# Forget-gate logits as four-tile fp32 steps inside the first channel stage, with the query units moved ahead

## The diff under test

The logits are taken from the raw x unit in plain fp32 with the norm's gain folded into the weights (`wf_g`), two 128-row chunks times two halves of the tokens on four 32-column tiles of one bank. Step 0 and step 1 stand after channel step 1, each later step one channel step ahead of its x unit. The request that reuses an x slot also waits for that unit's logit step. The query units of stage A are 15 instead of 12, the last six of them behind channel step 7; stage B has 17 own units instead of 20. Positions of work in `after` move with the units.

```diff
-OWN_A = shares([("Q", i) for i in range(12)], (0, 1, 1, 1, 2, 2, 2, 3))
-OWN_B = shares([("Q", i) for i in range(12, 16)] + [("ZL", i) for i in range(16)], (3, 3, 3, 2, 2, 2, 2, 3))
+OWN_A = shares([("Q", i) for i in range(15)], (0, 1, 1, 1, 2, 2, 2, 6))
+OWN_B = shares([("Q", 15)] + [("ZL", i) for i in range(16)], (2, 3, 2, 2, 2, 2, 2, 2))
...
                     if UNITS[BEFORE[n]][0] == "x":
 
                         sp.wait_ge(sq_made, 2 * UNITS[BEFORE[n]][1] + 2)
+                        sp.wait_ge(f_stepped, UNITS[BEFORE[n]][1] + 1)
...
+            def f_step(s):
+
+                n = AT["x", s]
+                pe.wait_ge(raw_loaded[SLOT[n]], 16 * LOADS[n])
+                for kk in range(2):
+                    for half in range(2):
+                        c = 2 * kk + half
+                        at = kk * S + half * S // 2
+                        mm = nc.tensor.matmul(bank[32 * c:32 * c + NH, 7, 0:S // 2], wf_g[:, 2 * s + kk, :],
+                                              raw(n)[:, at:at + S // 2], start=s == 0, stop=s == 7)
+                mm.then_inc(f_stepped, 1)
...
+                if s == 1:
+                    pe.wait_ge(wf_ready, 1)
+                    f_step(0)
+                    f_step(1)
...
                 for _, i in OWN_A[s]:
                     own_step("Q", i, 4)
-
-
-            pe.wait_ge(own_var, 1)
-            pe.wait_ge(wf_ready, 1)
-            for k in range(KC):
-                nc.tensor.matmul(bank[0:2 * NH, 7, :], wf_hl[:, k, :], xT_hi[:, k, :], start=k == 0, stop=False)
-                mm = nc.tensor.matmul(bank[0:2 * NH, 7, :], wf_hl[:, k, :], xT_lo[:, k, :], start=False,
-                                      stop=k == KC - 1)
-            mm.then_inc(f_done, 1)
+                if 1 <= s < 7:
+                    f_step(s + 1)
...
-                        mm = nc.tensor.matmul(bank[:, 6, t * NH:(t + 1) * NH], f_rows[:, t * P:(t + 1) * P],
-                                              fold_f[:], start=True, stop=True)
+                        mm = nc.tensor.matmul(bank[:, 6, t * NH:(t + 1) * NH], f_rows[:, (t % 2) * P:(t % 2 + 1) * P],
+                                              fold_f[:, t // 2, :], start=True, stop=True)
...
-                if n == 10:
-                    dve.wait_ge(wf_hi_ready, 1)
-                    nc.vector.tensor_tensor(wf_hl[:, :, NH:2 * NH], wf_raw[:], wf_hl[:, :, 0:NH].bitcast(F32),
-                                            ALU.subtract).then_inc(wf_ready, 1)
+                if n == AT["own", 0] + 1:
+                    dve.wait_ge(wf_loaded, 16)
+                    nc.vector.tensor_tensor(wf_g[:], wf_raw[:],
+                                            param[:, V_G:V_G + KC].unsqueeze(2).broadcast_to([P, KC, NH]), ALU.mult
+                                            ).then_inc(wf_ready, 1)
...
                 if (kind, i) == ("XB", 0):
-                    dve.wait_ge(f_done, 1)
-                    nc.vector.tensor_tensor(f_rows[:], bank[0:2 * NH, 7, :], rstd_x[0:2 * NH, :], ALU.mult
-                                            ).then_inc(f_copied, 1)
-                    convolve((0, 1), (3,))
+                    dve.wait_ge(f_stepped, 8)
+                    dve.wait_ge(consts_made, 1)
+                    for half in range(2):
+                        nc.vector.tensor_tensor(fold_f[:, half, :], ident[:, 32 * half:32 * half + NH],
+                                                ident[:, 32 * half + 2 * 32:32 * half + 2 * 32 + NH], ALU.add)
+                    for c in range(4):
+                        rows, tokens = slice(32 * c, 32 * c + NH), slice((c % 2) * S // 2, (c % 2 + 1) * S // 2)
+                        ins = nc.vector.tensor_tensor(f_rows[rows, :], bank[rows, 7, 0:S // 2], rstd_x[rows, tokens],
+                                                      ALU.mult)
+                    ins.then_inc(f_copied, 1)
```

More of the change, by code:

```diff
@@ L248, in hybrid_layer @@
         pair = own("pair", [P, P])
-        fold_f = own("fold_f", [2 * NH, NH])
+        fold_f = own("fold_f", [P, 2, NH])
         head_of_row = own("head_of_row", [NH, P])
@@ L252, in hybrid_layer @@
         wf_raw = own("wf_raw", [P, KC, NH])
-        wf_hl = own("wf_hl", [P, KC, 2 * NH], F32R)
-        f_rows = own("f_rows", [2 * NH, S])
+        wf_g = own("wf_g", [P, KC, NH])
+        f_rows = own("f_rows", [P, S // 2])
         neg_c = own("neg_c", [NH, S])
@@ L286, in hybrid_layer @@
         own_gained, own_summed = sem("own_gained"), sem("own_summed")
-        wf_hi_ready, wf_ready = sem("wf_hi_ready"), sem("wf_ready")
+        wf_ready, f_stepped = sem("wf_ready"), sem("f_stepped")
         own_squared, own_var, own_std, own_rstd = (sem(f"own_{s}") for s in ("squared", "var", "std", "rstd"))
@@ L298, in hybrid_layer @@
         q_copied, q_turned, q_ready = (sem(s) for s in ("q_copied", "q_turned", "q_ready"))
-        f_done, f_copied, f_turned, sp_neg, sp_exp, sp_ready, sp_turned, c_ready, bias_done, bias_copied = (
-            sem(s) for s in ("f_done", "f_copied", "f_turned", "sp_neg", "sp_exp", "sp_ready", "sp_turned",
+        f_copied, f_turned, sp_neg, sp_exp, sp_ready, sp_turned, c_ready, bias_done, bias_copied = (
+            sem(s) for s in ("f_copied", "f_turned", "sp_neg", "sp_exp", "sp_ready", "sp_turned",
                              "c_ready", "bias_done", "bias_copied"))
@@ L357, in by_rows @@
             return tile.rearrange("p (g b) o -> p b g o", g=2)
-        GATES_A = [("ZL", 1), ("XB", 2), ("XB", 3), ("ZL", 6)]
-        DECAYS_A = [("ZL", 6), ("XB", 4), ("ZL", 7), ("ZL", 8)]
+        GATES_A = [("ZL", 3), ("XB", 2), ("XB", 3), ("ZL", 7)]
+        DECAYS_A = [("ZL", 7), ("XB", 4), ("ZL", 8), ("ZL", 9)]
         GATES_B = (GROUP, GROUP + 1, GROUP + 2, GROUP + 3)
@@ L480, in _ @@
                     pe.wait_ge(own_squared, 1)
-                    nc.tensor.matmul(bank[:, 7, 0:2], pair[:], rstd_own[:].broadcast_to([P, 2]), start=True, stop=True
+                    nc.tensor.matmul(bank[:, 5, 0:2], pair[:], rstd_own[:].broadcast_to([P, 2]), start=True, stop=True
                                      ).then_inc(own_summed, 1)
@@ L776, in early @@
             def early(n):
-                if n == 7:
-                    act.wait_ge(wf_loaded, 16)
-                    activate(wf_hl[:, :, 0:NH], wf_raw[:], ACT.Copy).then_inc(wf_hi_ready, 1)
                 if n == 9:
@@ L875, in after @@
                     u_hi(0)
-                if (kind, i) == ("ZL", 7):
+                if (kind, i) == ("ZL", 8):
                     act.wait_ge(q_turned, 1)
                     activate(by_rows(q_all[:]), turned(7), ACT.Copy).then_inc(q_ready, 1)
-                if (kind, i) == ("Q", 15):
+                if (kind, i) == ("ZL", 1):
                     act.wait_ge(sp_neg, 1)
@@ L889, in after @@
                     decays(DECAYS_A.index((kind, i)))
-                if (kind, i) == ("ZL", 9):
+                if (kind, i) == ("ZL", 10):
                     for t in range(GROUP):
@@ L1005, in _ @@
             nc.gpsimd.memset(pair[:], 0.0)
-            nc.gpsimd.memset(fold_f[:], 0.0)
+            nc.gpsimd.memset(f_rows[:], 0.0)
             nc.gpsimd.memset(head_of_row[:], 1.0)
@@ L1022, in _ @@
             diagonal(pair[:], P, 0).then_inc(pool_step, 1)
-            diagonal(fold_f[:], NH, 0).then_inc(pool_step, 1)
             nc.gpsimd.affine_select(out=head_of_row[:], in_=head_of_row[:], compare_op=ALU.is_ge, fill=0.0, base=0,
                                     pattern=[[1, P]], channel_multiplier=-RUN).then_inc(pool_step, 1)
-            pool.wait_ge(pool_step, 3)
+            pool.wait_ge(pool_step, 2)
             diagonal(pair[:], P, -OWN).then_inc(pool_step, 1)
-            diagonal(fold_f[:], NH, -NH)
             nc.gpsimd.affine_select(out=head_of_row[:], in_=head_of_row[:], compare_op=ALU.is_ge, fill=0.0,
                                     base=RUN - 1, pattern=[[-1, P]], channel_multiplier=RUN).then_inc(pool_step, 1)
-            pool.wait_ge(pool_step, 5)
+            pool.wait_ge(pool_step, 4)
             diagonal(pair[:], P, OWN).then_inc(consts_made, 1)
@@ L1093, in after @@
                     square_decay(i - 2)
-                if (kind, i) == ("ZL", 9):
+                if (kind, i) == ("ZL", 10):
                     for t in range(GROUP):
                         drive(t)
-                if (kind, i) == ("ZL", 11):
+                if (kind, i) == ("ZL", 12):
                     for t in range(GROUP):
@@ L1119, in after @@
                     nc.gpsimd.tensor_tensor(y[:, 0, :], y[:, 0, :], gain_out[:, 0, :], ALU.mult).then_inc(y_gained, 1)
-            for n in range(AT["Q", 11] + 1, len(UNITS) + AHEAD):
+            for n in range(AT["Q", 14] + 1, len(UNITS) + AHEAD):
                 after(*UNITS[n - AHEAD])
@@ L1183, in early @@
                                             ).then_inc(own_gained, 1)
-                if n == 10:
-                    dve.wait_ge(wf_hi_ready, 1)
```

(28 more changed lines are left out.)

## The computation

```python
h = _rmsnorm(x, norm_g[l])
proj = jnp.einsum('bsd,dn->bsn', h, w_in[l])
q, k, v, f_logit, z_attn, x_lru, z_lru = jnp.split(proj, SPLITS, axis=-1)
log_f = jax.nn.log_sigmoid((f_logit + b_f[l]).astype(jnp.float32))
...
c = jnp.cumsum(log_f, axis=1).transpose(0, 2, 1)
```

## Where the time went without the edit

| | before |
|---|---|
| median of 3 runs | 321.43 us (321.35 to 322.22) |
| the profiled execution, its time | 321.81 us |
| its span on the slowest core | 320.1 us |
| TensorE busy | 296.4 us (93%) |
| VectorE busy | 165.4 us (52%) |
| ScalarE busy | 131.9 us (41%) |
| share of TensorE in the chain that ended last | 84% |
| fp32r matmul 128*128, 512 columns (L414 to L416), mean of a record | 394 to 406 ns |
| own-token matmul 128*64, 512 columns (L446), mean of a record | 601 ns |
| split of a weight unit, ScalarE (L739) / VectorE (L1149), mean | 1004 / 1664 ns |
| x unit: request to landing, median | 7.7 us |

### Profiler output for the unedited kernel

The page is one execution under the profiler, slowest core; times in us unless marked ns, Lnnn a source line. Parts: engine busy times, 40 slices in busy tenths (PEclk is TensorE's granted clock), DMA queues, the critical chain, the costliest instruction groups (busy, mean ns, idle before and its releaser), DMA issues.

```text
span 320.1 us, 4359 instructions; the slowest of 8 cores (315.6 to 320.1 us)
## 1 busy us (share of the span) xinstructions
PE 296.4 (93%) x1700; PEld 200.8 (63%) x1700; DVE 165.4 (52%) x199; ACT 131.9 (41%) x208; POOL 119.1 (37%) x93
## 2 busy tenths in 40 slices
PE   0689999999999989999979999999999999999991
PEld 0566666654677656656457767777835888888331
DVE  0799967637942810798368324357477412210202
ACT  1634422126107348712644567562436643432102
POOL 5799998500353336794023612268000000000010
PEclk9999999999999999999979999999999999999996
DMA  5998857888277464666899957869699999999922
GB/s 89 360 294 310 272 200 262 284 239 266 74 256 262 80 195 187 201 199 199 283 294 349 303 137 205 278 214 328 206 297 269 361 334 307 316 336 330 335 101 66
DMA packets 23539, 79.04 MB, mean 247 GB/s; under 512 B 2784, under 2 KB 2912, under 8 KB 23520
## 3 DMA queue, kind: packets, MB, share of 16 engines
q1 hardware_dynamic: 22768, 77.34, 75.4%
q10 hardware_dynamic: 752, 1.43, 2.1%
HBM read 78.24 MB, written 0.52 MB: 246 GB/s over the span
## 4 chain that ended last, share of the span: by engine, by line
PE 84%; DVE 8%; DMA 3%; ACT 2%; issue 1%; SPq 0%; ACTq 0%
PE bank L414 14%; PE bank L416 12%; PE bank L415 12%; PE bank L446 12%; PE bank L693 9%; PE bank L682 5%; PE bank L556 4%; PE bank L595 3%; PE bank L596 3%; PE bank L593 3%; DMA raw_ring<-in_x 3%; PE bank L568 2%; DVE xT_lo L1141 2%; DVE w_hl_ring L1149 1%; PE bank L490 1%; DVE h_own L1272 1%
## 5 line engine op out<-in xcount | busy, mean ns | idle before, releaser
L414 PE MATMUL bank<-xT_hi,w_hl_ring 128*128 128x512 f32 x128 | 52.0, 406 | 13.0 <-DVE w_hl_ring L1167 11.1
L415 PE MATMUL bank<-xT_lo,w_hl_ring 128*128 128x512 f32 x128 | 50.5, 394 | 0.0
L416 PE MATMUL bank<-xT_hi,w_hl_ring 128*128 128x512 f32 x128 | 50.4, 394 | 0.0
L1055 POOL TENSOR_TENSOR u_hl<-u,u_hl 128x512 fp32r<-128x512 f32 x8 | 16.7, 2090 | 68.8 <-ACT u_hl L739 68.8
L414 PEld LDWEIGHTS bank<-xT_hi,w_hl_ring 128*128 128x128 f32 x128 | 24.4, 191 | 26.4 <-DVE w_hl_ring L1167 11.1
L446 PE MATMUL bank<-raw_ring,own_g 128*64 128x512 f32 x164 | 40.1, 601 | 0.0
L1149 DVE TENSOR_TENSOR w_hl_ring<-raw_ring,w_hl_ring 128x1024 fp32r<-128x1024 f32 x15 | 25.0, 1664 | 23.4 <-ACT w_hl_ring L739 23.4
L1119 POOL TENSOR_TENSOR y<-y,gain_out 128x512 f32<-128x512 f32 x1 | 1.3, 1272 | 83.5 <-ACT junk L739 83.5
L1296 DVE TENSOR_TENSOR qk_lo<-bank,qk_hi 128x512 fp32r<-128x512 f32 x16 | 11.0, 690 | 34.4 <-ACT qk_hi L739 34.4
L416 PEld LDWEIGHTS bank<-xT_hi,w_hl_ring 128*128 128x128 f32 x128 | 24.3, 190 | 5.3
L415 PEld LDWEIGHTS bank<-xT_lo,w_hl_ring 128*128 128x128 f32 x128 | 24.5, 191 | 4.7
(11 more groups left out here) (199 smaller groups left out, 556.2 us busy)
## 6 DMA issues: line engine op xcount, KB each, us to landing
raw_ring<-in_Q SPq DMA_DIRECT2D x16, 512.0 KB, 6.8
raw_ring<-in_ZL SPq DMA_DIRECT2D x16, 512.0 KB, 6.2
raw_ring<-in_KT SPq DMA_DIRECT2D x11, 512.0 KB, 6.5
raw_ring<-in_ZA SPq DMA_DIRECT2D x9, 512.0 KB, 8.4
raw_ring<-in_XB SPq DMA_DIRECT2D x8, 512.0 KB, 5.8
raw_ring<-in_OL SPq DMA_DIRECT2D x8, 512.0 KB, 6.4
raw_ring<-in_OA SPq DMA_DIRECT2D x8, 512.0 KB, 19.2
raw_ring<-in_x SPq DMA_DIRECT2D x7, 512.0 KB, 7.7
```

The source lines that it names most:

```text
L414: nc.tensor.matmul(dst, a_hi, b_hi, start=start, stop=False)
L415: nc.tensor.matmul(dst, a_hi, b_lo, start=False, stop=False)
L416: return nc.tensor.matmul(dst, a_lo, b_hi, start=False, stop=stop)
```

## Timing with the edit

Run time went up by 3.3%.

The changed kernel takes 332.5 us (332.19 to 332.62) against 321.4: the ratio is 1.033, 95% interval 1.0295 to 1.0366, so 11 us slower. The profiled execution's slowest core has a span of 330.8 us (320.1 before); the median over the eight cores went from 317.9 to 329.3 us. On the chip of the first four experiments several executions were disturbed by a low clock on one die and are left out; where that leaves a kernel only two, both are given.

What follows compares the result with a forecast made beforehand. TensorE was taken to bound both channel stages. Stage A 6.5 us late, plus 0.8 for XB 0, less 2.8 in stage B, gave 4.5, cut to 4 us slower for overlap: 325.4 us, range 320.6 to 328.4.

Steps and rivals of the forecast that it cites:

- x unit 3 arrive late on an empty queue: Stage A: its request leaves at about 26 us, not 14.20, and the unit lands at 31.5 us instead of 25.10.
- the second gap: Ahead of XB 0: its split comes after the work on rstd_x, TensorE idles 5 us, XB 0 starts 0.8 us later.
- Three own steps fewer in stage B: Stage B: units moved to stage A shorten it by 2.8 us, taken off the sum.
- A logit step on four 32-column tiles: Stage A: about 0.5 us each, eight 3.8 us, if four tiles run side by side; 7.4 us if only two do.
- a possible gain: TensorE: eight logit steps replace the 7.4 us block on its path, alone a gain of 0 to 3.6 us.
- the 0.5 us that the forecast took off for overlap: Whole kernel: a small allowance for overlap that brought the sum of 4.5 us down to 4 us slower.
- a late channel step 3: Stage A: late x unit 3 lets this step begin near 38.2 instead of 33.5 us, 4.7 us lost.
- what follows: Rest of stage A: the later four logit steps and VectorE's backlog add about 2 us.
- the 5.5 allowed: SyncE's queue: x unit 3, requested at about 26 us, was estimated to land at 31.5 us.
- best case of 318 us: Whole kernel: the ring's depth absorbs the DMA gap, four tiles run fully side by side, 7.4 - 3.8 is kept; faster 0.13.

Runs made afterwards that it cites:

- the first four experiments: Changed kernel with logit steps on stored x and no slot wait (326.04 us); old order of units (330.66); both (323.7, 324.9); filler matmuls (325.98, 328.39).

## Looking back

### Why the prediction was wrong

**The main cause.** The kernel is 11 us slower because the logit steps make stage A longer and open two new waits of TensorE, each followed by a stretch at half clock, while the removed block of logit matmuls had cost almost nothing. The larger wait, with its half clock, is 6.1 us: a slot that held an x unit may be loaded again only after that unit's logit step, and the first such step stands behind channel step 1, so no request leaves SyncE's queue between 6.75 and 25.04 us, the DMA share from 20 to 30 us falls from 0.94 to 0.32, and on the slowest core TensorE idles 4.73 us ahead of channel step 3. With the logit steps reading the stored high part of x, and that wait gone, the kernel took 326.04 us and not 332.5. The eight logit steps themselves add 3.9 us to stage A; with 30 of the 32 matmuls of the old block taken out of the kernel before, and nothing in their place, it gained only 1.8 us (ratio 0.9944). The smaller wait: six query units ahead of XB 0 (the first channel step of stage B), without the block, leave 5.42 us of idle time while XB 0's weights are split. With 39 filler matmuls in the two gaps the clock stayed at 1.00, two executions took 325.98 and 328.39 us, and the first key unit behind stage B came 3.9 us sooner, counted from the start of stage A.

**What was right.** The direction, and the mechanism of both waits. The forecast had x unit 3 arrive late on an empty queue, and TensorE then idles, 4.73 us on the profiled core; the second gap was put at 5 us and measured as 5.42, with XB 0 11.75 us behind the end of stage A on the median core (0.7 us later than before; forecast 0.8). Three own steps fewer in stage B were put at 2.8 us; where the clock stayed at 1.00, stage B gave 2.6 (70.2 in place of 72.8 us). A logit step on four 32-column tiles was put at 0.5 us and took 0.54, so four 32-column tiles do run side by side. A plain fp32 matmul of 512 columns over the whole array takes 0.95 us here (78.76 to 79.71); four of half the columns, one after another, would take an estimated 1.9 us by that, so the tiles give about 3.5 times. The Trainium skill, "TensorE: Matmul & The Clock Gate", section "Measured speedup vs the span model", gives 2.38 times for three column tiles; the trace agrees in kind, with four.

**What was wrong: the time was forecast 4 us slower, 325.4 us, and the range ended at 328.4.** One term was put at nothing, one was too small, and the idea behind a possible gain did not hold. Stage A was 3.5 us worse than the sum had it (10.0 against 6.5), and stage B 2.4 us, all of that half clock; the 0.5 us that the forecast took off for overlap did not come either.

1. The half clock was left out. The sum counted each gap as idle time only. The profile after shows a granted clock of 0.50 from 38 to 44 us and from about 89 to 95 us, and channel steps of 7.9 and 8.0 us in place of 5.6: 2.2 and 2.4 us, 4.7 together on the slowest core. On the median core it is 1.7 and 2.4 us, 4.1 together, and with filler matmuls in both gaps, which keep the clock at 1.00, the first key unit came 3.9 us sooner. The kernel before has no such gap in either stage behind 30 us, but its trace shows the price later on: TensorE idles 2.29 us ahead of 163.12 us, and behind that the granted clock is 0.57 over 4 us, with 7 records in the first 2 us (columns: window, length, TensorE busy, clock, DMA share, GB/s).

```profile
163.12 0.47 PE L414 MATMUL bank<-u_hl,gate_hl 128*128 128x512 f32 x1 [2.29 <-ACT qk_rows L739]
...
164.00:166.00 2.00, 2.00 (x7) 0.57 0.94 270
166.00:168.00 2.00, 2.00 (x11) 0.57 0.96 301
```

The Trainium skill, same page, section "Why this matters for your kernels", warns of idle gaps between bursts of matmuls, since the clock then goes back to its lower level. The trace agrees: 0.50 behind 4.73 and 5.42 us.

2. The end of stage A was put at 6.5 us late: 4.7 for a late channel step 3 and about 2 for what follows. On the median core, counted from the start of TensorE's work, it is 10.0 us late: channel step 3 begins 5.8 us later, lasts 1.7 us longer at the half clock, and the later four logit steps add about 2.1; these are medians one by one and do not quite make up the 10.0. The about 2 us for the later steps was right; the start was 1.1 us too early and the half clock was missing. On the slowest core x unit 3 landed 7.2 us after its request (25.41 to 32.57) and not in the 5.5 allowed, for which no row was given: the page of the kernel before has 7.7 us as the median of x units. Over the eight cores it took 4.2 to 7.4 us, and the three cores with 4.2 to 4.3 are those that idled only 1.8 to 1.9 us. That requests issued just ahead of it and behind it share the DMA engines is a likely reason; it was not tested.

3. "It lies on TensorE's path" was no price. The prediction opened with the block of 7.4 us as if its replacement by the steps were worth up to 3.6 us net, and its best case of 318 us rests on that. TensorE was busy without a gap there, but VectorE's chain behind the end of stage A (reciprocal of rstd_x, norm, convolutions) keeps XB 0 back to 6.7 us and XB 1 (the second channel step) back to 17.4 us behind that end, and TensorE, with the block, came to XB 1 at 19.3: only the 1.9 us between the two could be won. Taking 30 of the 32 matmuls out of the kernel before, with nothing in their place, brought 1.8 us (ratio 0.9944), not 7. And with the logit steps on the stored x without the slot wait, and the old order of units as well, the kernel took 323.7 and 324.9 us beside 320.8 to 321.2: the eight steps cost 4 us in stage A, where TensorE has no wait to hide them, in exchange for matmuls that were almost free where they stood. Even without the slot wait and the new order the change is slower.

The order of the units is not at fault by itself: moved alone into the kernel before, it measured 321.17 us beside 320.86 (ratio 1.0014), since the logit block then covers the wait for XB 0's split; put back in the changed kernel, the old order gave 2 us (330.66).

**The ledger at the first key unit** (the first work behind stage B), medians over the cores: the logit steps 3.9 us (stage A of the kernel without the slot wait, counted from its own start, against the kernel before), the slot wait with its half clock 6.1, a later start of the execution 0.3, the later XB 0 0.7, stage B -0.4 (three own steps fewer, against 2.4 us of half clock). That is 10.6 of the 11.1 us; where the last 0.5 arose was not looked into.

### What to carry to other kernels

A unit that two readers use frees its slot when the later one is through: before a second reader is added to a raw buffer, look up when it comes in its engine's program order, and count the requests in the queue behind that slot. A busy stretch is worth only the distance to the next wait behind it: look at the other engines' chain that starts at the same event (here VectorE's), and subtract when it would have let the next step begin. Where a change opens an idle gap of some microseconds on TensorE, add to it the slow stretch behind: here 2.2 and 2.4 us behind gaps of 4.7 and 5.4 us, and 1.6 us behind gaps of 1.8 and 1.9 us on two cores. Look for such a pair, a gap and a lower clock, anywhere in the trace of the kernel before: it gives the price.

### What the runs showed of the hardware

The fall of the clock does not follow the length of the gap alone. In the changed kernel the gap ahead of channel step 3 differs from core to core; three cores idled 1.8 to 1.9 us, and on two of them the granted clock fell to 0.50 and the next step took 7.2 us, on the third it stayed at 1.00 and the step took 5.7. With the old order of units in the changed kernel all eight cores idled 2.9 us ahead of XB 0: on three of them that step still took 5.6 or 5.7 us, and on the others 7.1 to 8.4. On cores where the step kept its pace, TensorE waited 3.7 us at XB 1, in place of 0.9 to 2.2 on the rest: the half clock had eaten part of the second gap, and cost nothing more there, as XB 1 began 18.8 us behind the end of stage A on all eight. The kernel before without its logit block shows the same: 0.7 to 0.9 us of idle time ahead of XB 1 on four cores at half clock, 2.3 to 2.4 on the others, and XB 1 at 17.4 us on all.
